# Decode attention's key groups: eight of them moved from the input projection to the first phase

**Profile.** How to read it: one execution, slowest core, us unless ns; L and a number is a source line. 1 busy time by engine, 2 the same in 40 slices (tenths; PEclk the granted TensorE clock), 3 DMA queues, 4 the chain that set the end, 5 groups by cost and what they waited for, 6 DMA issues and landing times.

```text
span 1243.4 us, 30075 instructions
## 1 busy us (share of the span) xinstructions
PE 1196.9 (96%) x12826; PEld 1079.3 (87%) x12826; DVE 818.3 (66%) x1155; ACT 491.2 (40%) x754; POOL 89.4 (7%) x89
## 2 busy tenths in 40 slices
PE   9999999999999999998978898899999999999996
PEld 8999999999999988886546545599999999999995
DVE  4875895798467534254654544587895698579754
ACT  5432443244234325333543335233732244235423
POOL 0000000000020200000450012002000000000011
PEclk9999999999999999999989999999999999999998
DMA  6333222222224757645645888751232222312211
GB/s 211 110 97 113 102 94 94 103 102 103 102 74 131 281 180 246 216 141 179 218 158 167 296 294 290 238 212 62 74 118 98 102 102 80 141 70 103 102 35 70
DMA packets 56725, 177.41 MB, mean 143 GB/s; under 512 B 7185, under 2 KB 7442, under 8 KB 47250
## 3 DMA queue, kind: packets, MB, share of 16 engines
q1 hardware_dynamic: 53426, 169.48, 39.9%
q10 hardware_dynamic: 3168, 6.02, 1.4%
HBM read 164.64 MB, written 10.83 MB: 141 GB/s over the span
## 4 chain that ended last, share of the span: by engine, by line
PE 88%; DVE 6%; issue 2%; ACT 2%; DMA 1%; POOL 1%; SPq 0%; ACTq 0%; DVEq 0%; POOLq 0%
PE banks L385 36%; PE banks L590 29%; PE banks L1293 3%; PE banks L2112 2%; PE banks L2042 2%; PE banks L408 2%; PE banks L1040 2%; PE banks L1588 2%; PE banks L2307 2%; PE banks L2284 1%; PE banks L2299 1%; PE banks L1612 1%; PE banks L2387 1%; PE banks L2274 1%; DMA scratch<-early_gates 1%
## 5 line engine op out<-in xcount | busy, mean ns | idle before, releaser
L364 DVE TENSOR_TENSOR weights_lo<-weights_raw,weights_hi 128x1024 fp32r<-128x1024 f32 (+1 forms) x90 | 106.0, 1186 | 123.8 <-ACT weights_hi L356 123.1
L356 ACT ACTIVATE weights_hi<-weights_raw 128x1024 fp32r<-128x1024 f32 (+1 forms) x90 | 90.8, 1018 | 196.7 <-PE banks L385 173.4
L385 PE MATMUL banks<-hidden_hi,weights_hi 128*128 128x260 f32 x576 | 116.3, 283 | 0.0
L385 PE MATMUL banks<-hidden_hi,weights_lo 128*128 128x260 f32 x576 | 115.5, 282 | 0.0
L385 PE MATMUL banks<-hidden_lo,weights_hi 128*128 128x260 f32 x576 | 115.5, 282 | 0.0
L385 PE MATMUL banks<-x_hi,weights_hi 128*128 128x260 f32 x544 | 112.3, 287 | 0.0
L385 PE MATMUL banks<-x_lo,weights_hi 128*128 128x260 f32 x544 | 109.5, 283 | 0.0
L385 PE MATMUL banks<-x_hi,weights_lo 128*128 128x260 f32 x544 | 109.5, 283 | 0.0
L385 PEld LDWEIGHTS banks<-x_hi,weights_hi 128*128 128x128 f32 x544 | 84.1, 188 | 13.0 <-issue 11.7
L590 PE MATMUL banks<-x_sums_hi,more_weights_hi 128*128 128x260 f32 x320 | 90.6, 283 | 0.0
L590 PE MATMUL banks<-x_sums_hi,more_weights_lo 128*128 128x260 f32 x320 | 90.5, 283 | 0.0
(11 more groups left out here) (414 smaller groups left out, 3018.4 us busy)
## 6 DMA issues: line engine op xcount, KB each, us to landing
cache_pages<-in_cache_k SPq DMA_DIRECT2D x128, 256.0 KB, 3.5
weights_raw<-in_gate_up_b SPq DMA_DIRECT2D x22, 1024.0 KB, 4.8
weights_raw<-in_gate_up_a SPq DMA_DIRECT2D x21, 1024.0 KB, 4.8
cache_pages<-in_cache_v SPq DMA_DIRECT2D x56, 256.0 KB, 3.7
weights_raw<-in_w_in SPq DMA_DIRECT2D x13, 1024.0 KB, 4.9
projected<-in_cache_v SPq DMA_DIRECT2D x48, 256.0 KB, 3.8
weights_raw<-in_down_a SPq DMA_DIRECT2D x8, 896.0 KB, 4.6
weights_raw<-in_down_b SPq DMA_DIRECT2D x8, 896.0 KB, 4.6
```

The costliest lines, as they stand in the source:

```text
L356: nc.scalar.activation(WH[pr.slot(i, k)][:, 0:nk, :], RAW[slot][:, 0:nk, P * (k % 2):P * (k % 2) + P], ACT.Copy).then_inc(split_hi, 1)
L364: nc.vector.tensor_tensor(WL[pr.slot(i, k)][:, 0:nk, :], RAW[slot][:, 0:nk, P * (k % 2):P * (k % 2) + P], WH[pr.slot(i, k)][:, 0:nk, :].bi ...
L385: mm = nc.tensor.matmul(acc[s][:, a, 0:HALF], w[slot][:, t, :], x[:, k0 + t, HALF * a:HALF * a + HALF], start=begins and t == tiles[0] and ...
```

**Starting point.**

| what | before |
|---|---|
| time, median of 3 (lowest to highest) | 1246.28 us (1245.67 to 1246.4) |
| the profiled execution: time, span | 1245.18 us, 1243.4 us |
| PE busy, share of the span | 1196.9 us, 96% |
| PE's loads, DVE, ACT, POOL busy | 1079.3, 818.3, 491.2, 89.4 us |
| share of the chain that ended last: PE, DVE, ACT, DMA | 88%, 6%, 2%, 1% |
| mean granted TensorE clock | 0.992 |

**Computes.**

```python
def _attn_sample(q, k, v, lam, k_past, v_past):
    ...
    lp = jnp.einsum('bqhmd,bkhmd->bhmqk', q, k_past, preferred_element_type=jnp.float32)
    ln = jnp.einsum('bqhmd,bkhmd->bhmqk', q, k, preferred_element_type=jnp.float32)
    ...
    attn = _diff_weights(logits, lam).astype(v.dtype)
    return (jnp.einsum('bhqk,bkhe->bqhe', attn[..., :P], v_past)
            + jnp.einsum('bhqk,bkhe->bqhe', attn[..., P:], v))
```

**Patch.** The keys begin behind slab 18 rather than 10, so 8 groups rather than 16 are multiplied in the input projection. In the first phase, a call of `decode` multiplies two groups as long as the first of them is below 24, which are the first eight calls (the two of the opening, and those of levels 0, 1 and 2). ScalarE's copies of the first two quarters' logits move with them: to slab 25, and behind level 0. SyncE issues page groups 0 and 1 before the last five blocks of the input weights, and the others behind these.

```diff
+        FIRST_KEYS = 18
+
         def input_tensor(pe):
...
-                if j >= 10:
-                    if j == 10:
+                if j >= FIRST_KEYS:
+                    if j == FIRST_KEYS:
                         pe.wait_ge(g("query_set"), 8)
                         pe.wait_ge(g("rope_sin"), 5)
-                    decode_keys_tensor(pe, j - 10)
+                    decode_keys_tensor(pe, j - FIRST_KEYS)
...
-                if j in (17, 25):
-                    decode_logits_scalar(act, j // 25)
+                if j == 25:
+                    decode_logits_scalar(act, 0)
...
             def __init__(self):
-                self.n = N_IN - 10
+                self.n = N_IN - FIRST_KEYS
...
                     if self.n < N_GROUPS:
                         decode_keys_tensor(pe, self.n)
+                        if self.n < 2 * DEC + DEC:
+                            self.n += 1
+                            decode_keys_tensor(pe, self.n)
...
-                if not a and l == 2:
-                    decode_logits_scalar(act, 2)
+                if not a and l in (0, 2):
+                    decode_logits_scalar(act, 1 + l // 2)
...
             for n in range(8, 13):
                 input_block(n)
-                page_group(2 * n - 14)
-                page_group(2 * n - 13)
...
-            for k in range(12, 18):
+            for k in range(2, 10):
                 page_group(k)
...
-            for k in range(18, 2 * N_GROUPS):
+            for k in range(10, 2 * N_GROUPS):
                 page_group(k)
```

**After the run.** Slower: a run takes 1.9% more time than it did.

The change made the kernel slower. It took 1271.45 us (median of 5 runs, 1265.3 to 1273.58) against 1246.28 us before (1244.23 to 1246.48); the ratio is 1.0191, with a 95% interval of 1.0165 to 1.0216. The profiled execution of after is the fastest of its five (1265.3 us, span 1263.5 us), so the trace shows 20.1 us of span where the medians show 25 us.

The account below looks back on a forecast made before the run. The prediction took TensorE to bound the input projection and a chain through several engines the first phase. It summed 1246.3 - 8 + 4 + 3 + 3.5 + 0.5 = 1249.3 us, predicting 1249 us, between 1242 and 1255.

Parts of the forecast that it names:

- the price of the double pairs: First phase, first eight decode places, two groups each: +4 us at the opening, then +3, +3.5 and +0.5 us in the levels.
- The gain from the input projection: Input projection, where TensorE bounds: eight groups of 0.99 us leave, taking away 8 us.
- The wait: Second place of each pair finds empty slots in the two-group ring: about 2 us at the opening, 2 to 3 us later.
- The cover by other engines: Levels: gates' transfers, ScalarE, VectorE and GpSimd hold the chain, leaving +3, +3.5 (less cover) and +0.5 us (nearly hidden).
- The work itself: Added key matmuls in the first phase: 1 us more at each opening place, 2 us for each later pair, partly absorbed.
- The clock: Full clock was stated for TensorE in the input projection; the sum has no clock term for the first phase.
- The way to the other side: TensorE's slack in the levels covers work and waits, only the opening pays 4 us: 1242.3 us; chance of over 0.2% faster 0.24.

**Why the prediction was wrong.**

The forecast was 1249 us, from 1242 to 1255. Measured were 1271.45 us, 25 us above the kernel before (ratio 1.0191).

**The main cause.** Places (calls of `decode`) that multiply two groups of keys empty a ring that holds two. The next place, 3.5 us later at the opening, then waits for a whole reload. The last group of such a place began 10.4 to 11.4 us after the first group of the place before it, four times over, in the opening and in levels 0, 1 and 2; TensorE waited 19.8 us for pages there, and the first phase took 127.1 us instead of 97.9. A kernel with the double places and nothing moved, the same work in every stage, took 1271.73 us (ratio 1.0211), and its first phase 126.2 us. A kernel that has the move and the doubled matmuls, but lets the second group of a place use the first one's pages, took 1240.74 us (ratio 0.9948).

**The step that failed** is the price of the double pairs. The forecast gave 4 us to the pair of the opening, 3 to that of level 0, 3.5 to level 1 and 0.5 to level 2, 11 us in all. Measured from the phase's start they delayed what follows by 6.7, 7.9, 10.1 and 10.4 us, 35.1 us, of which 5.9 came back later in the phase: 29.2 us. Three terms were wrong: the wait of a pair, what other engines cover, and the clock.

**The gain from the input projection** was given as 8 us: right. TensorE was the bound there, and the stage ended 7.2 us earlier.

**The wait** was named rightly, as a ring of two groups and a second place that finds empty slots. Its size was wrong: 2 to 3 us a pair, where TensorE waited 4.8 to 5.1 us. The reload of two groups was put at 6.5 us, from issues 0.33 us apart that land 3.5 us later. Three things were missed:
- 0.33 us is how long an issue instruction is busy. The issues stand 0.52 us apart in the chain, with register moves between them.
- Between the two groups SyncE reads four page numbers, which takes 1.2 us and sits in the same in-order sequence.
- The last of eight transfers landed after 4.01 to 4.37 us, not after the median of 3.5 us.

From the end of the first group to the start of the last that made 9.5 us (572.85 - 563.36). With a sixteenth of each page loaded, the loop took 7.55 us from matmul to matmul instead of 10.5, and the kernel 1252.18 us (ratio 1.0068). With pages at hand it takes about 5.3 us, so the bytes are some 3 of the 5.2 us that a loop costs. Reading the page numbers of both groups ahead brought only 1268.12 us (ratio 1.0171), which the noise does not part from the change.

The Trainium skill, "DMA: Bandwidth & Descriptors", section "Anatomy of one DMA — SWDGE (gpsimd) path", puts a fixed cost of some 2.0 us on each DMA, most of it in its completion. This kernel's transfers go out from SyncE, another path, and 16 KB landed 1.5 us after issue here, so the figure is near but not the same; the measurement stands.

**The cover by other engines** holds the largest single error. Level 2's pair was to cost 0.5 us, since the chain there ran over GpSimd and a 5.20 us transfer of gates. It delayed level 3 by a further 10.4 us. The kernel issues TensorE's work in one order: the products that the levels need (Y, PT and Z) stand behind the waiting group, and in the trace they start only when that group is done. So each wait pushed the levels' own work back. The cover existed, but it is small and lies later, between levels 3 and 4, where 3.7 us came back: of the 35.1 us of all four pairs it hid 5.9 us in the end, not level 2's pair and a part of each other one.

**The work itself** was charged in full at the opening and in part in the levels. It is nearly free: with pages at hand the phase took 98.5 us with 24 groups against 97.93 us with 16, and 4.3 of the 4.9 us by which it lagged at level 3 had come back by the end.

**The clock** was left out of the sum. In the first phase the mean granted clock fell from 0.95 to 0.87, and behind a wait it read 0.50 (from 572 to 575 us). The kernel with double places alone does the same matmuls as before in 89.08 us of busy time instead of 81.88: 7.2 us of its 28.3 us are the lower clock, 21.0 us are idle. The changed kernel is busy for 11.3 us more than the one with pages at hand, which has the same matmuls. The Trainium skill, "TensorE: Matmul & The Clock Gate", section "HAM oscillation — how this bites in real kernels", tells of waits for a DMA after which TensorE starts slow each time. The trace agrees: the group behind each of the four waits took 1.93 us where one at full clock took 1.04.

**The way to the other side** was that slack covers all but the opening, 1242.3 us. With the waits taken out the kernel came to 1240.74 us, so the slack for work was there, but it could not cover the waits too. A third slot in the ring, with the same work and bytes, brought 1252.27 us (ratio 1.0063), which is still slower than before.

Left open: why the rest of the kernel, behind the first phase, was 1.9 us shorter in the trace of after.

**What to carry to other kernels.**

Before work with its own loads is bunched, count the ring's slots against the work between two bunches, and price the reload as a loop: last use, every instruction of the issuing engine in the path (not its busy time alone), the landing of the last transfer under load, and the first use. A wait pushes back everything that is queued behind it on the same engine, and here TensorE's clock fell on top. Slack has a size: in this phase it took back 4.3 of 4.9 us of delay when pages were ready, and 5.9 of 35.1 us when they were not.

**What the runs showed of the hardware.**

- The time to issue a transfer depends on its shape: 0.33 us for a page of 128 rows, but 0.47 us for 64 of its rows and 0.28 us for 8. That half a page takes longer to issue than a whole one was not expected, and no run tells why.
- The last of a loop's eight transfers landed 4.01 to 4.37 us after issue at 256 KB each (the changed kernel), 2.58 to 2.76 us at 128 KB and 1.52 to 1.57 us at 16 KB.
- Issuing sooner did not make the last transfer land sooner in the loop of the opening: the landing grew from 4.07 to 5.96 us when 1.2 us of SyncE's work left the path. In levels 1 and 2 it grew as well (4.01 to 5.08 and 4.33 to 5.57 us), in level 0 not (4.37 and 4.33).
